# Attention of a decoder block: the mask added by VectorE instead of TensorE, value columns padded with zeros

**Profiler page.** How to read it: one execution, slowest core, us unless ns; L and a number is a source line. 1 busy time by engine, 2 the same in 40 slices (tenths; PEclk the granted TensorE clock), 3 DMA queues, 4 the chain that set the end, 5 groups by cost and what they waited for, 6 DMA issues and landing times. The chain is left out here.

```text
span 4340.1 us, 75492 instructions
## 1 busy us (share of the span) xinstructions
PE 3992.7 (92%) x24028; PEld 3537.9 (82%) x24029; DVE 2637.1 (61%) x5025; ACT 1789.6 (41%) x3229; POOL 1613.3 (37%) x1163
## 2 busy tenths in 40 slices
PE   7997988996996699999999999999999999999975
PEld 6885877785775688989998899899899989899871
DVE  7776646544896555665574556666566545557644
ACT  3222335443331344544453444545445434445533
POOL 0000133553552333444443344444344434445333
PEclk9998989965996799999999999999999999999995
DMA  3112111113441456656563655666656535657644
GB/s 118 50 42 86 43 36 59 60 61 127 145 156 46 158 152 189 200 174 196 159 222 118 188 158 170 217 196 194 194 169 209 171 113 158 174 154 214 183 121 154
DMA packets 431722, 622.05 MB, mean 143 GB/s; under 512 B 20865, under 2 KB 287874, under 8 KB 431330
## 3 DMA queue, kind: packets, MB, share of 16 engines
q1 hardware_dynamic: 377538, 495.09, 35.1%
q0 software_dynamic: 37664, 85.26, 9.5%
q10 hardware_dynamic: 16128, 38.15, 2.2%
HBM read 529.40 MB, written 89.03 MB: 142 GB/s over the span
## 5 line engine op out<-in xcount | busy, mean ns | idle before, releaser
L1615 PE MATMUL ex_ps_ring<-ex_xT,ex_wg 128*128 128x256 f32 (+3 forms) x12288 | 1734.2, 303 | 8.0 <-issue 7.9
L1615 PEld LDWEIGHTS ex_ps_ring<-ex_xT,ex_wg 128*128 128x128 f32 x12288 | 1697.0, 189 | 46.3 <-issue 8.8
L1628 PE MATMUL ex_ps_y<-ex_wd,ex_actT 128*128 128x512 f32 x3888 | 945.1, 399 | 39.5 <-issue 20.4
L1628 PEld LDWEIGHTS ex_ps_y<-ex_wd,ex_actT 128*128 128x128 f32 x3888 | 721.0, 189 | 212.8 <-ACT ex_y L1715 26.8
L1765 DVE TENSOR_TENSOR ex_wg<-ex_raw,ex_wg 128x1024 fp32r<-128x1024 f32 x516 | 702.8, 1362 | 229.6 <-ACT ex_wg L1674 157.9
L1545 POOL DMA_INDIRECT hidden<-ex_y,ex_dest x162 | 255.4, 1577 | 929.3 <-ACT ex_y L1715 886.0
L1674 ACT CAST ex_wg<-ex_raw 128x1024 fp32r<-128x1024 f32 x384 | 402.6, 1048 | 359.1 <-PE ex_ps_ring L1615 308.6
L1568 POOL TENSOR_TENSOR ex_up<-ex_gate,ex_up 128x256 f32<-128x256 f32 (+2 forms) x256 | 327.9, 1281 | 379.7 <-DVE ex_up L1797 379.7
L1563 POOL TENSOR_TENSOR ex_gate<-ex_gate,ex_sig 128x256 f32<-128x256 f32 (+2 forms) x256 | 334.6, 1355 | 273.5 <-ACT ex_sig L1701 272.4
L1771 DVE TENSOR_TENSOR ex_wd<-ex_raw,ex_wd 128x1024 fp32r<-128x1024 f32 x256 | 358.1, 1399 | 15.2 <-ACT ex_wd L1689 14.6
L1789 DVE TENSOR_SCALAR ex_gate<-ex_ps_ring,ex_bias 128x256 f32<-128x256 f32 (+2 forms) x256 | 141.8, 554 | 337.7 <-PE ex_ps_ring L1615 337.6
(11 more groups left out here) (258 smaller groups left out, 4611.6 us busy)
## 6 DMA issues: line engine op xcount, KB each, us to landing
ex_raw<-in_w_gate_up SPq DMA_DIRECT2D x258, 1024.0 KB, 5.4
ex_raw<-in_w_down SPq DMA_DIRECT2D x128, 1024.0 KB, 5.1
branches<-at_o ACTq DMA_DIRECT2D x48, 264.0 KB, 2.1
mi_rows<-branches SPq DMA_DIRECT2D x16, 792.0 KB, 5.7
at_v<-values SPq DMA_DIRECT2D x48, 256.0 KB, 2.8
ga_x<-in_x SPq DMA_DIRECT2D x16, 512.0 KB, 3.3
ro_x<-in_x SPq DMA_DIRECT2D x16, 512.0 KB, 3.3
mi_x<-in_x SPq DMA_DIRECT2D x16, 512.0 KB, 3.5
```

The costliest lines, as they stand in the source:

```text
L1615: ins = pe.matmul(ring[i][:, 0:width], wG[i][:, a, k, :], xT[:, b, k, 0:width], start=(m == 0), stop=(m == 3 * KD - 1))
L1628: ins = pe.matmul(psY[j][:], actT[:, a, FU * fp + f, j * P:(j + 1) * P], wD[fp][:, b, f, :], start=(fp == 0 and m == 0), stop=(fp == DUNIT ...
```

**Timings so far.**

| what | value |
|---|---|
| median of three runs | 4344.02 us |
| the profiled execution's own time | 4341.86 us |
| its span in the trace | 4340.1 us |
| TensorE busy, whole span | 3992.7 us (92%) |
| VectorE busy | 2637.1 us (61%) |
| ScalarE busy | 1789.6 us (41%) |
| GpSimd busy | 1613.3 us (37%) |
| mean granted TensorE clock | 0.939 |
| 600 to 1040 us: TensorE, VectorE, ScalarE, GpSimd busy | 404.90, 228.59, 206.66, 220.01 us |
| 600 to 1040 us: granted clock | 0.80 |

**Task.**

```python
sc = jnp.einsum('bhrnqd,bhrnkd->bhrnqk', qb, kw, preferred_element_type=jnp.float32) * scale
rel = qpos - kpos
band = (rel >= 0) & (rel <= steps)          # 128 queries, previous and own block of 128 keys
mask = band[None] & (not_first | (kpos >= BAND_BLOCK)[None])
sc = jnp.where(mask, sc, NEG_INF)
m = jnp.max(sc, axis=-1, keepdims=True)
p = jnp.exp(sc - m)
l = jnp.sum(p, axis=-1, keepdims=True)
o = jnp.einsum('bhrnqk,bhrnkd->bhrnqd', p, vw) / l
```

**Patch.** VectorE reads the scores from PSUM, adds an fp32 mask, writes the sum to a new SBUF tile and takes the maximum in one tensor_tensor_reduce per head (four per unit, in place of one tensor_reduce). TensorE writes no mask. ScalarE reads the masked scores from SBUF, and TensorE may write the next scores as soon as the maxima are taken. The values lie in SBUF as 64 columns and 64 zeros per head, loaded in pieces of 64 columns, and each weighing matmul has 128 columns instead of 64: the two heads of a pair add into one 128-column piece of PSUM.

```diff
+LOWEST = -3e38
...
-        vb = [sb(f"v{r}", [P, W]) for r in range(4)]
-        mask_in_f32, identb, mask = sb("mask_f32", [P, 2 * P]), sb("identb", [P, P], BF16), sb("mask", [P, 2 * P], BF16)
+        vb = [sb(f"v{r}", [P, H, 2 * DH]) for r in range(4)]
+        mask = sb("mask", [P, 2 * P])
+        masked = [sb(f"masked{u}", [P, 2, 2, 2 * P]) for u in range(2)]
...
-                    sp.dma_start(vb[blk.j][:], scratch["v"][blk.tokens, :]).then_inc(v_in[blk.j], 16)
+                    sp.dma_start(vb[blk.j][:, :, 0:DH], scratch["v"][blk.tokens, :].rearrange("p (h c) -> p h c", h=H)
+                                 ).then_inc(v_in[blk.j], 16)
...
-                wait(pe, exp_done, n - 1)
-                cols = slice(blk.c0 * P, 2 * P)
-                for half in range(2):
-                    pe.matmul(psS[u][:, half, :, cols], identb[:],
-                              mask[:, cols].unsqueeze(1).to_broadcast([P, 2, (2 - blk.c0) * P]), start=True, stop=False)
+                wait(pe, top_ready, n - 1)
                 together = blk.has_prev and blk.j > 0
                 for pr in range(2):
-                    for a, b in SPLIT3:
-                        last = pr == 1 and (a, b) == SPLIT3[-1]
-                        for c in range(1 if together else blk.c0, 2):
+                    for c in range(1 if together else blk.c0, 2):
+                        for m, (a, b) in enumerate(SPLIT3):
...
-                for half in range(2):
-                    for pr in range(2):
-                        cols = slice(DH * head(u, half, pr), DH * head(u, half, pr) + DH)
+                for pr in range(2):
+                    h = head(u, 0, pr)
+                    cols = slice(DH * h, DH * h + 2 * DH)
+                    for half in range(2):
                         for c in range(blk.c0, 2):
+                            values = vb[(blk.j - 1 + c) % 4][:].rearrange("p h c -> p (h c)")
+                            c0 = 2 * DH * h + DH * half
                             ins = pe.matmul(psO[blk.j % 2][:, cols], probT[u][:, half, pr, c, :],
-                                            vb[(blk.j - 1 + c) % 4][:, cols], start=(c == blk.c0), stop=(c == 1))
+                                            values[:, c0:c0 + 2 * DH], start=(half == 0 and c == blk.c0),
+                                            stop=(half == 1 and c == 1))
...
-                            prob[u][:, half, pr, blk.c0 * P:2 * P], psS[u][:, half, pr, blk.c0 * P:2 * P], ACT.Exp,
+                            prob[u][:, half, pr, blk.c0 * P:2 * P], masked[u][:, half, pr, blk.c0 * P:2 * P], ACT.Exp,
...
-                v.tensor_reduce(top[u][:], psS[u][:, :, :, blk.c0 * P:2 * P], AX.X, ALU.max).then_inc(top_ready, 1)
+                wait(dve, exp_done, n - 1)
+                dve.sem_inc(masking, 1)
+                for half in range(2):
+                    for pr in range(2):
+                        cols = slice(blk.c0 * P, 2 * P)
+                        ins = v.tensor_tensor_reduce(masked[u][:, half, pr, cols], psS[u][:, half, pr, cols], mask[:, cols],
+                                                     1.0, LOWEST, ALU.add, ALU.max, top[u][:, half, pr:pr + 1])
+                ins.then_inc(top_ready, 1)
...
-            v.tensor_copy(identb[:], keep["ident"][:]).then_inc(mask_ready, 1)
-            v.tensor_copy(mask[:], mask_in_f32[:]).then_inc(mask_ready, 1)
+            for r in range(4):
+                v.memset(vb[r][:, :, DH:2 * DH], 0.0).then_inc(mask_ready, 1)
```

More of the change, by code:

```diff
@@ L640, in attention_stage @@
         blocks_hi, rest_go, blocks_split = sem("blocks_hi"), sem("rest_go"), sem("blocks_split")
-        scores_ready, top_ready, negmax_ready = sem("scores_ready"), sem("top_ready"), sem("negmax_ready")
+        scores_ready, masking, top_ready, negmax_ready = sem("scores_ready"), sem("masking"), sem("top_ready"), sem("negmax_ready")
         exp_done, probs_turned = sem("exp_done"), sem("probs_turned")
@@ L660, in _ @@
         def _(sp):
-            sp.dma_start(mask_in_f32[:], io["band"]).then_inc(mask_in, 16)
+            sp.dma_start(mask[:], io["band"]).then_inc(mask_in, 16)
             def body(group, before):
@@ L706, in scores @@
                                                     kb[part, b, 2 * u + pr, blk.j - 1:blk.j + 1, :],
-                                                    start=False, stop=last)
+                                                    start=(m == 0), stop=(m == 2))
                                 else:
@@ L710, in scores @@
                                                     kb[part, b, 2 * u + pr, (blk.j - 1 + c) % 4, :],
-                                                    start=False, stop=(last and c == 1))
+                                                    start=(m == 0), stop=(m == 2))
                 ins.then_inc(scores_ready, 1)
@@ L747, in body @@
                         weigh(*us[s - 2])
-            pe.wait_ge(mask_ready, 2)
+            pe.wait_ge(mask_ready, 4)
             us = units(over_groups(pe, body))
```

**Estimate beforehand.** A chain and TensorE's work were taken to bound 256-key blocks in turn, TensorE the 128-key blocks. Savings of 14 us, plus 26 at half clock or nearly 60 at full, were weighed to 45 us: 4299 us, range 4265 to 4350.

**After the run.** New time over old: 0.9871, so faster.

The change makes the kernel faster: 4282.80 us median of four runs (4280.87 to 4288.16) against 4337.55 us (4329.70 to 4354.27); the ratio is 0.9871, 95% interval 0.9837 to 0.9904. The prediction was 4299 us, range 4265 to 4350.

What follows compares the result with a forecast made beforehand.

Steps and rivals of the forecast that it cites:

- the time falls: Whole kernel: forecast 4299 us; faster by over 0.5% given a chance of 0.66, within 0.5% 0.22.
- padding costs little time: Weighing: padding should cost little, because a matmul of 64 columns already keeps the pace of a 128-column turn.
- The rival: GpSimd holds up the fused operation: maxima 3.6 us, a 256-key block 10.6 us, kernel 4383 us; slower given 0.12.
- was to end hardly later: 256-key blocks: the negation stands 1.29 us, evidently behind GpSimd's work, so slower maxima would hardly delay its end.
- the low clock: The 21 blocks of 128 keys, clock staying at half: 7.8 us a block, 26 us saved; weighed somewhat higher.
- the full one: The 21 blocks of 128 keys, if denser columns keep the full clock: nearly 60 us saved.
- the case that came true: Full clock kept by the denser columns: blocks of 128 keys take about 6.2 us, nearly 60 us saved.
- 0.5 saved in each of 27 blocks, 14 us: 256-key blocks: from about 9.3 to 8.8 us each, with the chain at 5.2 to 5.3 us.
- 3.5: 256-key blocks: TensorE's 4.07 us from turn to turn becomes about 3.5 without the mask's 0.59 us.
- 2.0 us a unit: VectorE's fused operation: estimated 0.5 us for 256 columns, 2.0 us per unit instead of 1.23.
- 26 us saved: 21 blocks of 128 keys at half clock: without the mask, 7.8 us each from a 4.0 us chain plus 3.8 of TensorE.

**Why the prediction was right, and which of its steps missed.**

**The main cause.** The gain is TensorE's clock, and the columns that the padding adds to the weighing (the product of probabilities and values) hold it. A block is 128 queries; those of the third dilation have 128 keys each, most of the others 256. In the third dilation the granted clock was 0.50 before and 1.00 after, a block went from 9.09 to 6.68 us, and the 16 blocks from 139.3 to 102.7 us: 36.7 of the 47 us that attention gave. Of the 10 us in the first two dilations, 6.9 come from two blocks of the second that had run while the clock was down (0.72 and 0.77 in the two windows of 20 us from 780 to 820 us before); they took 13.61 and 10.34 us and now take 8.28 and 8.76.

With the mask moved to VectorE and the values not padded the kernel took 4357.2 us, slower than the 4332.5 us of the kernel before; with the values padded and the mask left on TensorE it took 4287.7 us; with both, 4282.8 us, and the ranges of the last two overlap. With the mask moved, no padding, and each weighing matmul made 128 columns wide by streaming the next head's values as well, it took 4292.1 us: it is the columns of the weighing that count and not the padded layout. Columns added elsewhere did not do as well: with two more matmuls per unit (four heads of a block), whose results nothing read, the unpadded kernel took 4370.8 us, and its clock was 1.00 in the first two dilations but came and went in the third. Why is open.

The Trainium skill says in "TensorE: Matmul & The Clock Gate", section "What's actually happening", that the default is the throttled state, 1.2 of 2.4 GHz, and that activity releases it. The trace agrees on the two levels: stretches of the third dilation stand at 0.50 or at 1.00 of 2.4 GHz. The busy share of the profile, which is modelled, does not tell the level here: TensorE was busy 100% of 80 us at 0.50 before, 97% of 40 us at 0.50 in the kernel without padding (39.00 of 40), and 70% of 60 us at 1.00 after (41.97 of 60).

**Point by point.** That the time falls, and to within 4265 to 4350 us, was right (4282.8). That padding costs little time was right: 16 weighing instructions take 1.95 us with 128 columns against 1.90 with 64. The rival, that GpSimd would hold up VectorE's fused operation (mask added and maximum taken in one), did not come: over 384 of them it took at most 426 ns. The negation, VectorE's small operation that scales the maxima for the exponentials, was to end hardly later, as it waits in any case for GpSimd, which splits the queries and keys of a later block. That was right: in the blocks of 256 keys that were read it ended 2.66 us after the turn (TensorE's transposition of the probabilities) before it began, in both kernels.

The Trainium skill says in "SBUF — State Buffer", section "SBUF: two separate sides", that VectorE and GpSimd have a pair of ports in common that one instruction holds for its whole length, that a tensor_scalar can enter a mode that takes this pair, and that an operation of VectorE with at most one input in SBUF, outside such modes, does not contend for it. The traces agree: the negation, a tensor_scalar, takes 0.17 us when GpSimd is idle and 0.86 us beside a split, ending 0.02 us after it, while the fused operation, with one input in PSUM, keeps its 0.42 us.

**Steps that missed.** First, the clock. The prediction saw that the denser columns might keep it, but weighed the low clock "somewhat higher". Its terms add up to 40 us saved with the low clock (14 and 26) and 74 us with the full one (14 and 60), so the 45 us that it forecast all but leave the full clock out. The clock stayed up, and the time fell by 55 us (4337.6 to 4282.8). That the forecast of 4299 us came so close is luck in part: the clock was judged wrong, and the case that came true was sized too large. It had blocks of 128 keys at 6.2 us; they took 6.68, since in both of their units the negation took about 1 us beside GpSimd's work (1.05 and 0.90 in two units that follow each other); with the negation folded away they took 5.75.

Second, "0.5 saved in each of 27 blocks, 14 us" for the blocks of 256 keys: such a block went from 9.31 to 9.09 us, 0.22 saved. Without the two blocks that the low clock had held up, some 3 us of the 10 are left for all of this. TensorE's part of a block, from one turn to the next with no wait, went from 4.07 to 3.69 us and not to 3.5: the wider weighing takes 0.05 us of the difference back, and the rest of the 0.59 us that the mask's matmuls had taken seems to have overlapped its neighbours already. The other part, from the start of the fused operation to the turn, is 5.09 us as against 5.13, but it starts 0.30 us after the turn before it instead of 0.11. The fused operation itself was estimated too dear, 2.0 us a unit; four of them follow each other every 0.345 us and take 1.46, but the time that this leaves goes into the negation's wait for GpSimd. With the negation folded into the fused operation the block took 8.35 us and the kernel 4249.9 us: the negation with its wait had held the block.

Third, the case that the forecast leaned on, "26 us saved" at half clock by taking the mask off TensorE. No run had the padding and the low clock together; in the nearest, with the mask moved and no padding, at a clock of 0.50, the third dilation's blocks took 8.5 us and not 7.8, and the dilation 132.2 us, 7 us less than before. That gain was lost again ahead of it: the first two dilations took 322 us, 25 us more than before, as the clock now lapsed in blocks of 256 keys (0.82 from 700 to 760 us) where it had stood at 1.00 while TensorE wrote the mask. Work taken from TensorE was counted only as time; that its clock could fall for it was not in the sum.

**What to carry to other kernels.**

Look at the granted clock of each stretch before work is taken off TensorE. Here removing the mask's matmuls lost it where it had stood at 1.00 (0.82 from 700 to 760 us), and wider weighing matmuls that kept their pace won it back where TensorE had been busy all of the time at 0.50. Test the two halves of such a change apart; here one half alone lost 25 us and the other alone gained 45. When a small operation of VectorE takes several times its usual duration and ends just after one of GpSimd, fold it into its neighbour rather than shorten what comes before it; here that gave another 33 us (4282.8 to 4249.9).

**What the runs showed that was not expected.**

Adding work that nothing reads lifted the clock of the unpadded kernel from 0.82 to 1.00 between 700 and 760 us, and in the third dilation's stretches at 1.00 a block took 7.5 us instead of 8.5; the kernel was no faster for it (4370.8 us), as the added matmuls took 1.94 us in every unit of 256 keys and a block of 256 keys 10.87 us. And without the mask's writes, a kernel whose TensorE was busy 89% of the time from 700 to 760 us (53.55 of 60) had a clock of 0.82 there; before, with 91% (54.47 of 60), it was 1.00. With the padding in place, moving the mask off TensorE cost the third dilation 8 us (102.7 instead of 94.7) and gave the first two 3.6 us (286.6 instead of 290.2).
